# Key, query and value weights of the attention layer go to TensorE unsplit, in fp32

## The chip, the cores and the metric

The kernel runs on the 8 cores of one Trainium2 chip, one program per core with no traffic between them. The metric is the device time of the slowest core in microseconds (us). Before the change it is 625.31 us, the median of 3 runs (624.27 to 650.26).

## The reference, cut to what matters

One inference step of a decoder with one retention layer and one attention layer, each followed by a SwiGLU layer. All data is fp32. The part that the change touches is the projection of keys, values and queries at the start of the attention layer:

```python
def _shared_kv(x, pos, ln_kv, w_kv, k_norm):
    kv = _rms(x, ln_kv) @ w_kv                      # (L, 1024) @ (1024, 512)
    k = _rope(_rms(k, k_norm), pos)
def _window_layer(x, pos, kk, vv, mask, ln, w_q, q_norm, sink, w_o, banded):
    q = (_rms(x, ln) @ w_q).reshape(B, L, N_HEADS, HEAD_DIM)   # (L, 1024) @ (1024, 1024)
    q = _rope(_rms(q, q_norm), pos)
    o = _sink_attend(q, kk, vv, mask, sink.reshape(N_KV_HEADS, GROUP))
    return o.reshape(B, L, N_HEADS * HEAD_DIM) @ w_o
def _forward(...):
    x = x + retention_layer(x)[0]; x = x + _swiglu(x, ln_ffn[0], ...)
    k_new, v_new = _shared_kv(x, pos, ln_kv, w_kv, k_norm)
    x = x + _window_layer(x, ...); x = x + _swiglu(x, ln_ffn[1], ...)
```

The model width is 1024, the window 128, there are 16 query heads over 4 key heads of 64. Each core owns 64 tokens of the prompt and 4 tokens of one sample (N1 = 68 columns), and also computes keys and values of the 128 tokens before its own (NL = 196 columns).

## The kernel before, in words

All weights arrive as one stream of 216 chunks of 128 x 1024 fp32 (512 KB each), in the order in which TensorE uses them. SyncE issues the loads. From chunk 67 on there are ten raw slots, so the load of chunk i waits until chunk i - 10 has left its slot. A chunk leaves it by being split: ScalarE writes the high part (`split_hi`, a copy to fp32r, L601), then VectorE writes the low part (`split_lo`, raw minus high, L1411), which also frees the raw slot. There are eight split slots; the split of chunk n waits until TensorE has used chunk n - 8 (semaphore `used`). TensorE multiplies split operands: high by high, low by high, high by low. `three` does this with three matmuls (L951 to L953). `wide` does it with two (L958, L959; for the last tile L960 in place of L958), the first taking the high and low halves of 196 moving columns in one matmul of 392.

The chunks of the attention layer are 130 and 131 (keys), 132 to 139 (queries), 140 and 141 (values) and 142 to 149 (output projection). Then come 44 chunks of the last layer's first product (150 to 193) and 22 of its second (194 to 215).

The order on every engine is written out by hand. Both ScalarE and VectorE run splits of coming chunks between their other work: `ahead(c)` splits as far as `split_until` allows while chunk c is in use, and `split_before(c)` splits all chunks below c at that point of the program. An engine runs its instructions in order, so a split in front of another instruction delays it.

In the attention layer TensorE runs: keys (two chunks, 196 moving columns, weights stationary), the sums of squares, queries (the 68 activations stationary, 512 weight columns moving), with the sums for the key norm between the two halves, values (activations stationary, 68 and then 128 columns of them, 256 weight columns moving). During the values, at k = 6, it turns the first half of the queries to columns (`query_columns(0)`). After the values come two pairs of scores, a wait for the evacuated values (`v1_done`), matmuls that only keep the engine busy (`keep_warm`, L1203), `query_columns(1)`, more scores, the softmax with turns of the probabilities (`turn`), the attended values, and the output projection (`for k, half in ...`, chunks 142 to 149). Then each half of the result is added on VectorE (`x2_tok`), turned on TensorE (`turned_rows`, L1335), split, and the last layer starts.

ScalarE evacuates queries (`query_rows`, L817 and L601), takes roots, copies turned queries (`q_own`, `qs_rep`), evacuates `kout`, `v_own` and `v_halo` (the last two release `v1_done`), and computes the exponentials. VectorE norms and turns queries, takes the largest scores (`largest`), inverts the sums (`inverse_sums`), and splits the attended output (`o_lo`).

## Time and profile before

| what | value |
|---|---|
| the profiled execution's own time | 626.19 us |
| its span on the slowest core (core 0) | 624.6 us |
| spans of all cores | 614.7 to 624.6 us |
| PE busy | 588.5 us, 94% of the span |
| PE weight loads busy | 522.9 us, 84% |
| DVE busy | 460.1 us, 74% |
| ACT busy | 359.1 us, 57% |
| POOL busy | 128.8 us, 21% |
| chain that ended last: PE, DMA, DVE, ACT | 67%, 11%, 9%, 5% |

Times are microseconds from the first instruction. PE is TensorE, DVE VectorE, ACT ScalarE, POOL GpSimd, SP SyncE. A matmul record lasts from its start to a modelled end, and successive ones overlap, so the cost of a matmul in a row of them is the distance from start to start. The granted clock (PEclk) is 1.00 at 2.4 GHz and 0.50 at 1.2 GHz. Some matmul records can be missing. The keys, queries and values run from 460 to 486 us on core 0, the softmax to 507, the output projection to 521, and the last layer to the end.

### The profile page before, as it was taken

Reading aid. Unit: us, or ns where it says so; the run is one execution under the profiler, and the core shown is the slowest. Engines: PE = TensorE matmul, PEld = TensorE weight load, DVE = VectorE, ACT = ScalarE, POOL = GpSimd, SP = SyncE. Lnnn points to the kernel's source line nnn. Section 1 sums busy time; section 2 is a strip of 40 time slices with the busy share of each in tenths; the row PEclk is TensorE's granted clock in tenths of the full one; section 3 lists DMA queues with packets and bytes.
Section 4 is the critical chain, followed back from the end, with each engine's and each line's share of the span. In section 5 each row is a group of like instructions: output and inputs, shape, how many; then the busy total and the mean of one; then the engine's idle time right before and its main releaser. Section 6 shows DMA issues by size and latency. Waiting matters only on the chain.

```text
span 624.6 us, 11837 instructions; the slowest of 8 cores (614.7 to 624.6 us)
## 1 busy us (share of the span) xinstructions
PE 588.5 (94%) x3870; PEld 522.9 (84%) x3870; DVE 460.1 (74%) x679; ACT 359.1 (57%) x569; POOL 128.8 (21%) x141
## 2 busy tenths in 40 slices
PE   7779999999999999998899999999999889999896
PEld 6779998999999989997899999999996665566553
DVE  4578557677758776776889877767779667998784
ACT  5535134435544445555587766656565677987772
POOL 0063031402150222023434555421010100000000
PEclk9979999999999999997899999999999699999989
DMA  8975144553554162463899966737665357999992
GB/s 237 328 226 169 34 119 148 175 168 95 177 194 169 47 210 83 134 205 102 267 334 343 300 242 217 237 117 256 198 218 189 109 166 220 297 341 344 302 353 84
DMA packets 36739, 127.31 MB, mean 204 GB/s; under 512 B 4233, under 2 KB 6302, under 8 KB 36680
## 3 DMA queue, kind: packets, MB, share of 16 engines
q1 hardware_dynamic: 33056, 117.23, 57.9%
q0 software_dynamic: 2272, 8.23, 4.1%
q10 hardware_dynamic: 1352, 1.11, 0.7%
q8 instruction: 32, 0.52, 0.3%
q14 instruction: 27, 0.22, 0.1%
HBM read 123.77 MB, written 3.03 MB: 203 GB/s over the span
## 4 chain that ended last, share of the span: by engine, by line
PE 67%; DMA 11%; DVE 9%; issue 5%; ACT 5%; POOL 1%; SPq 0%; DVEq 0%; ACTq 0%; POOLq 0%
PE ps L958 23%; PE ps L959 12%; PE ps L951 6%; DMA raw<-in_w 6%; PE ps L953 6%; PE ps L952 6%; PE ps L960 3%; DMA row_raw<-in_xrow 2%; PE ps L992 2%; PE ps L993 2%; DVE w_lo L1411 2%; ACT w_hi L601 2%; DVE lo L1411 2%; DMA w_raw<-in_wr 2%; PE ps L1013 1%
## 5 line engine op out<-in xcount | busy, mean ns | idle before, releaser
L1411 DVE TENSOR_TENSOR w_lo<-w_raw,w_hi 128x1024 fp32r<-128x1024 f32 x82 | 104.5, 1278 | 24.3 <-ACT w_hi L601 23.9
L601 ACT ACTIVATE w_hi<-w_raw 128x1024 fp32r<-128x1024 f32 x83 | 87.0, 1054 | 32.1 <-PE ps L993 12.0
L1411 DVE TENSOR_TENSOR lo<-raw,hi 128x1024 fp32r<-128x1024 f32 x67 | 81.0, 1221 | 10.2 <-ACT hi L601 9.4
L601 ACT ACTIVATE hi<-raw 128x1024 fp32r<-128x1024 f32 x67 | 69.6, 1054 | 7.4 <-DMA raw<-in_w 4.6
L958 PE MATMUL ps<-x2g,hi 128*128 128x392 f32 x182 | 54.4, 361 | 0.0
L1411 DVE TENSOR_TENSOR w_lo<-raw,w_hi 128x1024 fp32r<-128x1024 f32 x38 | 45.8, 1221 | 7.3 <-ACT w_hi L601 7.0
L959 PE MATMUL ps<-x2g,lo 128*128 128x196 f32 x208 | 48.8, 255 | 0.0
L601 ACT ACTIVATE w_hi<-raw 128x1024 fp32r<-128x1024 f32 x38 | 39.4, 1052 | 6.8 <-DMA raw<-in_w 6.2
L958 PE MATMUL ps<-x2g,w_hi 128*128 128x392 f32 x126 | 39.0, 370 | 0.4 <-DVE x2g L1415 0.4
L959 PEld LDWEIGHTS ps<-x2g,lo 128*128 128x128 f32 x208 | 39.3, 190 | 0.0
L1411 DVE TENSOR_TENSOR lo<-w_raw,hi 128x1024 fp32r<-128x1024 f32 x28 | 33.7, 1223 | 7.4 <-ACT hi L601 7.0
L992 PE MATMUL ps<-xg,w_hi 128*128 128x256 f32 x128 | 34.6, 290 | 3.0 <-DVE w_lo L1411 3.0
L951 PE MATMUL ps<-S_hi,xr_hi 128*128 128x192 f32 (+1 forms) x128 | 36.6, 286 | 0.6 <-DVE S_lo L1411 0.4
L601 ACT ACTIVATE u_hl<-ps,gain 128x192 fp32r<-128x192 f32 (+1 forms) x32 | 14.2, 447 | 38.7 <-PE ps L953 38.7
L952 PE MATMUL ps<-S_lo,xr_hi 128*128 128x192 f32 (+1 forms) x128 | 36.2, 283 | 0.0
L953 PE MATMUL ps<-S_hi,xr_lo 128*128 128x192 f32 (+1 forms) x128 | 36.2, 283 | 0.0
L959 PE MATMUL ps<-x2g,w_lo 128*128 128x196 f32 x144 | 34.5, 258 | 0.2 <-DVE x2g L1415 0.2
L958 PEld LDWEIGHTS ps<-x2g,hi 128*128 128x128 f32 x182 | 34.3, 188 | 0.2 <-issue 0.2
L958 PE MATMUL ps<-xg,w_hi 128*128 128x392 f32 x112 | 33.9, 364 | 0.0
L993 PE MATMUL ps<-xg,w_hi 128*128 128x260 f32 x128 | 33.9, 287 | 0.0
L958 PE MATMUL ps<-hid,hi 128*128 128x392 f32 x107 | 31.9, 365 | 0.0
L468 POOL TENSOR_TENSOR hid<-hid_f,hid 128x196 fp32r<-128x196 f32 x22 | 30.0, 1364 | 9.0 <-ACT hid L601 9.0
(385 smaller groups left out, 1780.2 us busy)
## 6 DMA issues: line engine op xcount, KB each, us to landing
raw<-in_w SPq DMA_DIRECT2D x105, 512.0 KB, 7.4
w_raw<-in_wr SPq DMA_DIRECT2D x64, 512.0 KB, 3.8
w_raw<-in_w SPq DMA_DIRECT2D x47, 512.0 KB, 5.4
row_raw<-in_xrow SPq DMA_DIRECT2D x4, 512.0 KB, 11.3
s<-in_state POOLq DMA_DIRECT2D x4, 512.0 KB, 5.4
out_st_s<-s POOLq DMA_DIRECT2D x4, 512.0 KB, 5.0
dec<-in_dec POOLq DMA_DIRECT2D x4, 384.0 KB, 4.4
x_raw<-in_x SPq DMA_DIRECT2D x4, 320.0 KB, 7.8
```

The source lines that it names most:

```text
L468: tt = lambda out, a, b, op: G.tensor_tensor(out, a, b, op)
L601: copy = lambda out, src, **kw: S.activation(out, src, ACT.Copy, **kw)
L951: pe.matmul(out, w[0], x[0], start=start, stop=False)
L952: pe.matmul(out, w[0], x[1], start=False, stop=False)
L953: return pe.matmul(out, w[1], x[0], start=False, stop=stop)
L958: pe.matmul(out, w[0], x, start=first, stop=False)
L959: done = pe.matmul(out[:, 0, :], w[1], x[:, 0, :], start=False, stop=False)
L960: return pe.matmul(out, w[0], x, start=False, stop=True) if last else done
L992: pe.matmul(ps[:, 1, KA * x:KA * x + KA], w[wi], xg[:, xi, k, 0:KA], start=first, stop=end)
L993: last = pe.matmul(ps[:, 2 + x, 0:KB], w[wi], xg[:, xi, k, KA:NX], start=first, stop=end)
L1013: last = pe.matmul(ps[:, bank, 256 * (t % 2):256 * (t % 2) + NQ], k_t[:, b, x, cols], q_t[:, b, x, TD:NL], start=(x == 0), stop=(x == 1))
L1411: tt = lambda out, a, b, op: V.tensor_tensor(out, a, b, op)
```

## The change

The twelve chunks 130 to 141 are never split. TensorE takes them from the raw slots as fp32, and the activations that they meet (`hkv`, `hq`) are one fp32 tile each and no longer a high and a low one. Each pair of `wide` and each triple of `three` in these three projections becomes one fp32 matmul. The raw slot of such a chunk is freed by TensorE's use (`used`) and not by a split. Split slots are numbered over split chunks alone. The key result no longer comes in two halves of a PSUM bank, so its copy and add go, and VectorE reads it from PSUM in the multiplication by the norm. `split_before` calls in the attention layer are set anew: the output projection's chunks are split earlier. `keep_warm` uses fp32 matmuls of 98 columns in place of fp32r matmuls of 392.

```diff
+WHOLE_CHUNKS = tuple(range(N_K1, N_O1))
+SPLIT_CHUNKS = [c for c in range(N_ALL) if c not in WHOLE_CHUNKS]
...
-        hq = place("hq", [2, KT, N1], F32R)
-        hkv = place("hkv", [2, KT, NL], F32R, x2g_at)
+        hq = place("hq", [KT, N1])
+        hkv = place("hkv", [KT, NL], F32, x2g_at)
...
+        def raw_free(c):
+
+            return (used, c + 1) if c in WHOLE_CHUNKS else lo_ready(c)
...
-            while n < min(N_ALL, limit) and slot_free(n) <= c:
+            while n < min(N_ALL, limit) and slot_free(n) <= c and not c <= n - RAW2 < N_O1:
...
-                    sp.wait_ge(*lo_ready(i - RAW2))
+                    sp.wait_ge(*raw_free(i - RAW2))
...
+                if n in WHOLE_CHUNKS:
+                    return
...
-                copy(hkv[:, 0, m, :], x2[:, m, :], scale=g_col(G_KV, m)).then_inc(h_hi_done, 1)
+                copy(hkv[:, m, :], x2[:, m, :], scale=g_col(G_KV, m)).then_inc(h_done, 1)
...
-            for x in range(2):
-                act.wait_ge(used, N_K1 + x + 1)
-                copy(k1[:, x, :], halves(x, NL)[:, 1, :]).then_inc(k1_b, 1)
...
-            split_before(N_O1 + 1)
+            split_before(N_O1 + 2)
             query_root(0)
-            split_before(N_O1 + 2)
+            split_before(N_O1 + 4)
             query_rows(1)
             query_root(1)
             S.activation(table_warm, eps, ACT.Exp)
             query_columns(0)
-            split_before(N_O1 + 4)
+            split_before(N_O1 + 7)
...
-                    pe.wait_ge(h_lo_done, 2 * k + 1)
+                    pe.wait_ge(h_done, 2 * k + 1)
...
-                last = wide(halves(x, NL), tile(N_K1 + x, k), hkv[:, :, k, :], k == 0, k == KT - 1)
+                last = pe.matmul(ps[:, x, 0:NL], raw_of(N_K1 + x)[0][:, P * k:P * k + P], hkv[:, k, :], start=(k == 0), stop=(k == KT - 1))
...
-                    pe.matmul(halves(bank, NL), hkv[:, 0, 0, 0:P], hkv[:, :, 0, :], start=True, stop=True)
+                    pe.matmul(ps[:, bank, 0:NL // 2], some[:, 0:P], some[:, 0:NL // 2], start=True, stop=True)
...
-                        last = three(ps[0:N1, Q_BANKS[half], :], (hq[:, 0, k, :], hq[:, 1, k, :]), w, k == 0, k == KT - 1)
+                        last = pe.matmul(ps[0:N1, Q_BANKS[half], :], hq[:, k, :], w, start=(k == 0), stop=(k == KT - 1))
...
-                    last = three(ps[0:n, bank, 0:2 * P], (hkv[:, 0, k, cols], hkv[:, 1, k, cols]), w, k == 0, k == KT - 1)
+                    last = pe.matmul(ps[0:n, bank, 0:2 * P], hkv[:, k, cols], w, start=(k == 0), stop=(k == KT - 1))
...
-                dve.wait_ge(h_hi_done, 2 * m + 1)
-                stt(hkv[:, 1, m, :], x2[:, m, :], g_col(G_KV, m), hkv[:, 0, m, :].bitcast(F32), ALU.mult, ALU.subtract).then_inc(h_lo_done, 1)
-                dve.wait_ge(h_hi_done, 2 * m + 2)
-                stt(hq[:, 1, m, :], x2[:, m, 0:N1], g_col(G_ATT, m), hq[:, 0, m, :].bitcast(F32), ALU.mult, ALU.subtract).then_inc(h_lo_done, 1)
...
-            for x in range(2):
-                dve.wait_ge(k1_b, x + 1)
-                last = tt(k1[:, x, :], k1[:, x, :], halves(x, NL)[:, 0, :], ALU.add)
...
-            tt(k1[:, :, :], k1[:, :, :], over(rstd2[:, :], 2), ALU.mult).then_inc(k1_raw, 2)
+            dve.wait_ge(used, N_K1 + 2)
+            tt(k1[:, :, :], ps[:, 0:2, 0:NL], over(rstd2[:, :], 2), ALU.mult).then_inc(k1_raw, 2)
...
             turned_queries(0)
-            split_before(N_V1 + 2)
+            split_before(N_O1 + 2)
             normed_queries(0)
             summed_queries(1)
             turned_queries(1)
+            split_before(N_O1 + 5)
...
             inverse_sums(0)
-            split_before(N_O1 + 1)
+            split_before(N_O1 + 6)
             inverse_sums(1)
             largest(2)
-            split_before(N_O1 + 2)
             largest(3)
             inverse_sums(2)
             inverse_sums(3)
             largest(4)
-            split_before(N_O1 + 4)
+            split_before(N_O1 + 7)
             inverse_sums(4)
```

The change moves splits on ScalarE and VectorE. The first place is ScalarE around the end of the value projection, from the second root of the queries to the evacuation of the values (`hi` and `w_hi` are high parts, `raw` and `w_raw` the raw slots, `v_own` and `v_halo` the values). Before:

```order
L823 ACTIVATE small<-small,cst 68x8
L847 ACTIVATE small<-cst 128x1
L601 ACTIVATE q_own<-ps 128x2x128
L601 ACTIVATE qs_rep<-ps 128x2x8 x2
L601 ACTIVATE w_hi<-w_raw 128x1024 x2
L601 ACTIVATE kout<-ps 68x256
L601 ACTIVATE v_own<-ps,small 68x256
L601 ACTIVATE v_halo<-ps,small 128x256
```

And now:

```order
L833 ACTIVATE small<-small,cst 68x8
L857 ACTIVATE small<-cst 128x1
L612 ACTIVATE q_own<-ps 128x2x128
L612 ACTIVATE qs_rep<-ps 128x2x8 x2
L612 ACTIVATE hi_87<-w_raw 128x1024
L612 ACTIVATE hi_87<-raw_86 128x1024
L612 ACTIVATE w_hi<-raw_86 128x1024
L612 ACTIVATE kout<-ps 68x256
L612 ACTIVATE v_own<-ps,small 68x256
L612 ACTIVATE v_halo<-ps,small 128x256
```

Between the copies of turned queries and the values there were two splits (chunks 144 and 145), and there are now three (chunks 146, 147 and 148).

The second place is VectorE from the last of the largest scores to the addition of the first half of the output projection (`lo` and `w_lo` are low parts, `o_lo` the low part of the attended values). Before:

```order
L1762 TENSOR_SCALAR small<-small 128x2
L1411 TENSOR_TENSOR w_lo<-w_raw,w_hi 128x1024 x2
L1767 RECIPROCAL small<-small 128x2
L1411 TENSOR_TENSOR o_lo<-ps,o_hi 128x4x64
L1411 TENSOR_TENSOR o_lo<-ps,o_hi 128x4x4
L1411 TENSOR_TENSOR w_lo<-w_raw,w_hi 128x1024
L1411 TENSOR_TENSOR lo_88<-raw_86,hi_87 128x1024 x2
L1411 TENSOR_TENSOR o_lo<-ps,o_hi 128x4x64
L1411 TENSOR_TENSOR o_lo<-ps,o_hi 128x4x4
L1411 TENSOR_TENSOR lo_88<-raw_86,hi_87 128x1024 x3
L1411 TENSOR_TENSOR w_lo<-raw_86,w_hi 128x1024 x2
L1411 TENSOR_TENSOR x_tok<-x_tok,ps 68x512
```

And now:

```order
L1772 TENSOR_SCALAR small<-small 128x2
L1426 TENSOR_TENSOR w_lo<-raw_86,w_hi 128x1024
L1777 RECIPROCAL small<-small 128x2
L1426 TENSOR_TENSOR o_lo<-ps,o_hi 128x4x64
L1426 TENSOR_TENSOR o_lo<-ps,o_hi 128x4x4
L1426 TENSOR_TENSOR w_lo<-raw_86,w_hi 128x1024
L1426 TENSOR_TENSOR o_lo<-ps,o_hi 128x4x64
L1426 TENSOR_TENSOR o_lo<-ps,o_hi 128x4x4
L1426 TENSOR_TENSOR w_lo<-raw_86,w_hi 128x1024
L1426 TENSOR_TENSOR lo_88<-raw_86,hi_87 128x1024 x3
L1426 TENSOR_TENSOR x_tok<-x_tok,ps 68x512
```

Before the fifth inverse (L1767, now L1777) there were two splits and there is now one (chunk 148). From there to the addition to `x_tok` there were eight, and there are now five: one before the second `o_lo` and four behind it.

## Rows read from the trace of the kernel before

**Rows 1.** whole run: span and mean granted TensorE clock of each core

```profile
core 0: 624.6 us, clock 0.974
...
core 3: 614.7 us, clock 0.988
```

**Rows 2.** timeline of TensorE in the projections: start, duration, engine, line, operation, count

```profile
460.54 0.37 PE L958 MATMUL ps<-hkv,w_hi 128*128 128x392 f32 x1
...
461.99 0.37 PE L958 MATMUL ps<-hkv,w_hi 128*128 128x392 f32 x1
...
473.10 0.40 PE L951 MATMUL ps<-w_hi,hq 128*68 128x512 f32 x1
...
476.57 0.39 PE L951 MATMUL ps<-hi,hq 128*68 128x512 f32 x1
...
479.45 0.28 PE L951 MATMUL ps<-hi,hkv 128*128 128x256 f32 x1
...
480.86 0.28 PE L951 MATMUL ps<-hi,hkv 128*128 128x256 f32 x1
```

**Rows 3.** groups by line and form: busy us, mean ns | idle before; matmuls, then weight loads

```profile
L1013 PE MATMUL ps<-q_t,k_t 128*128 128x192 f32 x64 | 11.2, 329 | 0.3 <-issue 0.3
...
L1082 PE MATMUL ps<-s,qd 128*68 128x512 f32 x16 | 7.5, 592 | 0.0
...
L1013 PEld LDWEIGHTS ps<-q_t,k_t 128*128 128x128 f32 x64 | 10.4, 190 | 0.5 <-issue 0.5
...
L959 PEld LDWEIGHTS ps<-x2g,lo 128*128 128x128 f32 x208 | 39.3, 190 | 0.0
```

**Rows 4.** timeline of TensorE, core 0: where it waited, in brackets

```profile
478.37 0.31 PE L951 MATMUL ps<-hi,hkv 128*68 128x256 f32 x1 [0.25 <-DVE lo L1411]
...
482.43 0.30 PE L951 MATMUL ps<-hi,hkv 128*68 128x256 f32 x1 [1.06 <-DVE lo L1411]
...
486.32 1.17 PE L1250 MATMUL ps<-k,q_own 32*128 32x196 f32 x16 [0.39 <-ACT qs_rep L601]
...
489.19 1.60 PE L1203 MATMUL ps<-hkv 128*128 128x392 f32 x6 [1.70 <-ACT v_halo L601]
...
506.83 0.42 PE L951 MATMUL ps<-hi,o_hi 128*68 128x512 f32 x1 [0.49 <-DVE o_lo L1411]
...
519.86 0.43 PE L1335 MATMUL ps<-cst,x_tok 68*128 68x68 f32 x4 [1.02 <-DVE x_tok L1411]
```

**Rows 5.** timeline of ScalarE, core 0, around the end of the value projection

```profile
486.06 2.01 ACT L601 ACTIVATE w_hi<-w_raw 128x1024 fp32r<-128x1024 f32 x2
...
488.57 0.48 ACT L601 ACTIVATE v_halo<-ps,small 128x256 f32<-128x256 f32 x1
```

**Rows 6.** timeline of VectorE, core 0, before and in the output projection

```profile
502.29 2.36 DVE L1411 TENSOR_TENSOR w_lo<-w_raw,w_hi 128x1024 fp32r<-128x1024 f32 x2
...
504.56 0.16 DVE L1767 RECIPROCAL small<-small 128x2 f32<-128x2 f32 x1
...
519.03 0.68 DVE L1411 TENSOR_TENSOR x_tok<-x_tok,ps 68x512 f32<-68x512 f32 x1
```

**Rows 7.** core 0 by stretch: PE, PEld, DVE, ACT, POOL busy; PEclk, DMA share, GB/s

```profile
490.00:494.00 4.00, 4.00 (x23) 3.00 (x25) 2.46 (x6) 2.65 (x11) 1.09 (x3) 0.50 0.17 37
...
560.00:580.00 20.00, 20.00 (x92) 12.11 (x91) 17.69 (x20) 15.25 (x20) 0.00 (x0) 1.00 1.01 345
```

**Rows 8.** the same for core 3

```profile
490.00:494.00 4.00, 2.88 (x33) 2.12 (x26) 3.07 (x8) 3.19 (x12) 0.00 (x0) 1.00 0.55 163
```

**Rows 9.** timeline of TensorE, core 3: same two places as on core 0

```profile
485.95 1.31 PE L1203 MATMUL ps<-hkv 128*128 128x392 f32 x6 [1.70 <-ACT v_halo L601]
...
500.39 0.42 PE L951 MATMUL ps<-hi,o_hi 128*68 128x512 f32 x1 [0.50 <-DVE o_lo L1411]
```

**Rows 10.** SyncE's queue, core 0: the last weight loads issued

```profile
600.47 1.57 SPq L457 DMA_DIRECT2D w_raw<-in_w  x2
```

**Rows 11.** weight loads of core 0 from 455 us on: issue to landing

```profile
DMA to landing us min/median/max: 3.4/11.4/15.0
```

More of the change, by code:

```diff
@@ L388, in raw_of, with split_number @@
             return w_raw[:, slot, :], w_in[slot], 16 * (before + i // RAW2 + 1)
+        def split_number(c):
+            return c - sum(w < c for w in WHOLE_CHUNKS)
         def split_of(c):
@@ L393, in split_of @@
                 return w_hi[:, c % SPLIT, :], w_lo[:, c % SPLIT, :]
-            slot = (c - N_MORE) % SPLIT2
+            slot = (split_number(c) - N_MORE) % SPLIT2
             return (hi2[:, slot, :], lo2[:, slot, :]) if slot < MORE_SPLIT else (w_hi[:, slot - MORE_SPLIT, :], w_lo[:, slot - MORE_SPLIT, :])
@@ L405, in slot_free @@
                 return max(c - SPLIT + 1, 0)
-            if c < N_MORE + SPLIT2:
-                return 0 if c < N_MORE + MORE_SPLIT else N_MORE
-            return c - SPLIT2 + 1
+            i = split_number(c)
+            if i < N_MORE + SPLIT2:
+                return 0 if i < N_MORE + MORE_SPLIT else N_MORE
+            return SPLIT_CHUNKS[i - SPLIT2] + 1
         def split_until(c):
             n, limit = c + 1, c + SPLIT + max(c - N_MORE + 2, 0) // 2
-            while n < min(N_ALL, limit) and slot_free(n) <= c:
+            while n < min(N_ALL, limit) and slot_free(n) <= c and not c <= n - RAW2 < N_O1:
                 n += 1
@@ L898, in _ @@
             attended(0)
-            split_before(N_O1 + 7)
+            split_before(N_FIN1)
             turned(4)
@@ L967, in chunk_ready, with whole_ready @@
                 pe.wait_ge(*lo_ready(c))
+            def whole_ready(c):
+                pe.wait_ge(*raw_of(c)[1:])
             def queries(h, x):
@@ L1200, in keep_warm @@
             def keep_warm(bank, n):
+                some = hkv[:, :, :].rearrange("p k t -> p (k t)")
                 for _ in range(n):
-                    pe.matmul(halves(bank, NL), hkv[:, 0, 0, 0:P], hkv[:, :, 0, :], start=True, stop=True)
+                    pe.matmul(ps[:, bank, 0:NL // 2], some[:, 0:P], some[:, 0:NL // 2], start=True, stop=True)
             def key_sums():
@@ L1214, in query_rows @@
                     c = N_Q1 + 4 * half + n
-                    chunk_ready(c)
+                    whole_ready(c)
                     if half and n == 0:
@@ L1219, in query_rows @@
                         if half == 0:
-                            pe.wait_ge(h_lo_done, 2 * k + 2)
-                        w = tuple(part[:, 512 * (k % 2):512 * (k % 2) + 512] for part in split_of(c))
-                        last = three(ps[0:N1, Q_BANKS[half], :], (hq[:, 0, k, :], hq[:, 1, k, :]), w, k == 0, k == KT - 1)
+                            pe.wait_ge(h_done, 2 * k + 2)
+                        w = raw_of(c)[0][:, 512 * (k % 2):512 * (k % 2) + 512]
+                        last = pe.matmul(ps[0:N1, Q_BANKS[half], :], hq[:, k, :], w, start=(k == 0), stop=(k == KT - 1))
                     last.then_inc(used, 1)
@@ L1297, in _ @@
                 if k % 4 == 0:
-                    chunk_ready(c)
-                w = tuple(part[:, i:i + 2 * P] for part in split_of(c))
+                    whole_ready(c)
+                w = raw_of(c)[0][:, i:i + 2 * P]
                 for bank, n, cols in ((2, N1, slice(0, N1)), (3, HALO, slice(N1, NL))):
-                    last = three(ps[0:n, bank, 0:2 * P], (hkv[:, 0, k, cols], hkv[:, 1, k, cols]), w, k == 0, k == KT - 1)
+                    last = pe.matmul(ps[0:n, bank, 0:2 * P], hkv[:, k, cols], w, start=(k == 0), stop=(k == KT - 1))
                 if k % 4 == 3:
@@ L1790, in _ @@
                 if u == 0:
-                    split_before(N_O1 + 7)
+                    split_before(N_FIN1)
             split_before(N_FIN1 + 4)
```

14 lines of the change are left out of this document (7 added, 7 removed).

## The prediction

> **What bounds the kernel now.** I read the spans of the cores first [rows 1]: core 0 is the slowest with 624.6 us, and it is the core of all rows below unless another is named. Its profiled execution took 626.19 us, 0.88 above the median of 625.31. The changed stage starts at 460 us; ahead of it nothing that the change touches is waited for.
>
> Next the timeline of TensorE [rows 2]. In keys, queries and values it works without a break for most of the time: the distances from start to start are the cost. The waits in brackets [rows 4] are few: 0.25 and 1.06 us for the low parts of the value chunks, 0.39 for the turned queries, and then 1.70 for the evacuated values. After that the softmax is a chain of short steps between engines until the output projection starts at 506.83.
>
> The last layer is different. From 560 to 580 us the DMA share is 1.01 at 345 GB/s [rows 7], and the last two chunk loads are issued at 600.47 [rows 10]. A chunk can be loaded only when the tenth before it has been split, and that one only when TensorE has used the eighth before it, so the loads run at most 18 chunks ahead of TensorE. That holds after the change too, since no chunk near the last layer is whole. The stream of the last layer thus starts when the output projection lets it, and runs its length. I take it that a shift of the end of the output projection moves the end of the kernel one to one. The question is therefore by how much that point moves.
>
> **Matmuls, what they cost.** Before, from [rows 2]: a `wide` pair of the keys takes (461.99 - 460.54) / 5 = 0.290 us, a 512-column matmul of the queries (476.57 - 473.10) / 15 = 0.231, a 256-column one of the values (480.86 - 479.45) / 12 = 0.1175. With 16 pairs, 48 and 48 matmuls that is 4.6 + 11.1 + 5.6 = 21.4 us.
>
> After, each is an fp32 matmul. The trace has fp32 matmuls elsewhere, and each call is two records there [rows 3]: L1013 has 64 records for 32 calls. Four stretches of 16 records make 11.2 us, so the distance is (11.2 / 4 - 0.329) / 15 = 0.165 us for 192 columns. L1082 has four stretches of four: (7.5 / 4 - 0.592) / 3 = 0.428 us for 512 columns. On the line between them 196 columns cost 0.168 and 256 cost 0.218. The keys have 16 calls of two records, 5.4 us; the queries 16, 13.7 us; the values 16, 7.0 us. The sum is 26.1 us, **4.7 us more** than before. The clock is 2.4 GHz in all these rows.
>
> The bounds of this term: if a record cost no more than a 512-column fp32r one does (0.231, so 0.462 a call) the queries would take 7.4 us, and the three stages would be 6 us shorter than that sum; the row of L1082 speaks against it. From above, if the weight load of each record [rows 3] were not hidden, 48 records with 128 stationary columns (32 of the keys, 16 of the values) would each pay 0.19 us more, 9.1 us. The distance of 0.165 in L1013 is smaller than its load of 0.190 and its matmul of 0.329, so its loads are hidden, with the same 128 columns. I take 4.7.
>
> The loads deserve a closer look. An fp32 weight load (L1013) and an fp32r one (L959) both last 190 ns [rows 3]. The Trainium skill, page "TensorE: Matmul & The Clock Gate", section "Weight-path perf modes — Fast Weight Load (FWL) and DoubleRow", says that loads of 128 weights go faster unless the input is FP32. If fp32r counted as other than FP32 there, the change would lose a fast load; by the page's factor of four the 48 loads would then cost an estimated 6.8 us more. The two equal rows speak against that.
>
> **Waits that go.** The value chunks need no low part: 0.25 + 1.06 = 1.3 us. The whole chunks are requested early enough: the value chunks as soon as the keys are used, at about 466, and they are needed at about 481, against at most 15.0 us to landing [rows 11], which just fits. So the values end 4.7 - 1.3 = 3.4 us later. The wait of 0.39 for the turned queries goes as well, since ScalarE and VectorE no longer carry splits of the queries' chunks and have the first half ready early. The first scores start at 486.32 + 3.4 - 0.39 = 489.3 instead of 486.32 and end 1.17 later, at 490.5.
>
> **What is late next** is ScalarE. Its two splits at the end of the values last 2.01 us, so 0.95 each from start to start, and `v_halo` ends 3.0 us after they start, at 489.05 [rows 5]. Now there are three splits there, behind the copies of the turned queries. TensorE turns them at k = 6 of the values, with four calls of 0.44 still to come and a few transposes: at about 487.0. Copies end at 487.6, three splits at 490.5, and `kout`, `v_own` and `v_halo` take the same 1.0 as before: 491.5. TensorE's warm matmuls start there instead of at 489.19: **+2.3 us**. I take off 0.2 for a short wait of TensorE before the key sums, which goes too. VectorE must split 146 behind ScalarE's first of the three, then find the largest scores and norm the second queries; by its durations this ends within the warm matmuls, so the rest of the softmax moves by the same **2.1 us**.
>
> **What is given back.** Ahead of the fifth inverse VectorE had two splits, 502.29 to 504.56, and now has one [rows 6]. That frees 1.14 us, but TensorE's own warm matmuls end 0.49 before the output projection starts [rows 4], so only **0.45** comes back. In the output projection VectorE reaches the addition of the first half at 519.03 [rows 6], straight out of splits, and TensorE waits 1.02 for it [rows 4]. Behind the second `o_lo` it now has four splits instead of five, 1.14 us less, so the addition comes when its sum is ready, about when TensorE is two matmul triples from its end: **0.8** comes back. The splits and low parts that go from the stage before (460 us and earlier) lie beside a TensorE that is fully busy there: nothing.
>
> **The sum**: 2.1 - 0.45 - 0.8 = +0.85, on 626.19 gives 627.0 for such an execution, and 626.2 on the median.
>
> **Rivals.**
>
> *The clock stays up.* From 490 to 494 us core 0 has 0.50 of the clock, 1.2 GHz [rows 7], just after its 1.70 us wait; core 3 has 1.00 there [rows 8] after the same wait. From the warm matmuls to the output projection core 0 takes 506.83 - 489.19 = 17.64 us and core 3 500.39 - 485.95 = 14.44 [rows 4, 9]. The half clock costs 3.2 us. After the change the wait is 491.3 - 490.5, about 0.8 to 1.1 us, and no wait of 1.06 precedes it; waits of 1.02 and 1.06 elsewhere in [rows 4] are in stretches at full clock. So the dip may go on all cores: 626.2 - 3.2 = 623.0. Against it: one dipping core among eight is enough to keep the time. Chance 0.28.
>
> *Chunks come late.* The output projection's chunks 146 to 148 are requested only when TensorE has used query chunks 136 to 138, the last at about 479.5. With the 3.4 us of an unloaded load [rows 11] it lands at 483, long before ScalarE wants it at 489.5. With the median of 11.4 it lands at 490.9, and ScalarE, which runs in order, holds back `v_halo` by about 1.6 us; TensorE's wait grows beyond 1.70 and all cores dip. The time is 627.8 or, with a core that did not dip before now setting the end, up to 629. I say 628.5, slower than before. It decides from a landing time of 10 us. Chance 0.13.
>
> *The loads get ahead.* Chunks 152 to 157 are requested some 10 us earlier, in a stretch where the DMA share is 0.17 [rows 7]. If the last layer profits although the 18-chunk limit stands, up to three chunks at 512 KB / 345 GB/s = 1.5 us each come off: 626.2 - 4.5 = 621.7. Chance 0.08.
>
> *Weight loads are not hidden* or fp32 runs slower in these shapes: 626.2 + 9.1 = 635.3. Chance 0.04.
>
> **How the numbers follow.** The main case has the rest, 0.47, with a range of its own from 624.3 to 628.3. Predicted is 626.2. The 8-in-10 range takes in the dip that goes and the late chunks, and leaves out the weight loads and most of the prefetch: 621.8 to 629.3. A measurement of this kernel tells about 2%, 12.5 us, from no change. Below 612.8 none of the cases reaches, above 637.8 only a worse form of the last: faster 0.02, same 0.96, slower 0.02.
>
> **What would show it.** Right: queries at 0.86 us a call, values ending about 3.4 us later against the start of the keys; no bracket in the values; warm matmuls about 2 us later; the output projection's last wait near 0.2. Wrong: a distance between fp32 records far from these, ScalarE waiting for DMA at chunks 146 to 148, a granted clock of 1.00 on all cores in the softmax, or an end that does not move with the end of the output projection.

## The result

The changed kernel takes 627.51 us on the median of 15 runs (626.25 to 640.88), the kernel before 625.31. The ratio is 1.0043, with a 95% interval of 1.0029 to 1.0057: 2.7 us slower, between 1.8 and 3.6. By the bound of 2% that is no change. Run again beside the experiments, it gave 1.0035 (1.0019 to 1.0052). In some executions the cores of one die, or of both, run at a lower clock for long stretches and take longer: the medians and spreads of the times take these in, and the ratios and the four cores that are given of e2 below leave them out.

The spans and granted clocks of three cores of the changed kernel. They answer to [rows 1]:

```profile
core 0: 627.3 us, clock 0.968
...
core 3: 626.6 us, clock 0.968
...
core 7: 623.5 us, clock 0.979
```

TensorE's timeline on core 0 of the changed kernel answers to [rows 2] and [rows 4] (columns as there; successive records of one group stand in one row):

```profile
461.02 2.49 PE L1205 MATMUL ps<-hkv,raw 128*128 128x196 f32 x14
...
467.17 3.60 PE L1237 MATMUL ps<-raw,hq 128*68 128x512 f32 x8
...
481.57 5.34 PE L1316 MATMUL ps<-raw,hkv 128*68 128x256 f32 x24
...
487.00 1.89 PE L1316 MATMUL ps<-raw,hkv 128*68 128x256 f32 x8
488.73 0.38 PE L1252 MATMUL ps<-cst,k 128*68 128x128 f32 x2
489.04 0.47 PE L1265 MATMUL ps<-k,q_own 32*128 32x196 f32 x4
...
491.75 2.77 PE L1218 MATMUL ps<-hkv 128*128 128x98 f32 x12 [1.75 <-ACT v_halo L612]
...
505.46 2.46 PE L1218 MATMUL ps<-hkv 128*128 128x98 f32 x10
...
512.02 0.42 PE L961 MATMUL ps<-w_hi,o_hi 128*68 128x512 f32 x1
...
524.30 0.44 PE L1350 MATMUL ps<-cst,x_tok 68*128 68x68 f32 x4 [0.24 <-DVE x_tok L1426]
```

There is no bracket from the keys to the first scores any more, and the last wait of the output projection fell from 1.02 to 0.24. The wait for `v_halo` is still there, 1.75 after 1.70.

The stages by core, from starts in the timelines (us; K is the first key matmul, W the first warm matmul, O the first matmul of the output projection, L the first of the last layer):

| stretch | before | changed |
|---|---|---|
| K to first query matmul | 5.42 | 6.15 |
| queries to first value matmul | 12.76 | 14.40 |
| values to first scores | 7.95 | 7.47 |
| first scores to W | 2.87 | 2.71 |
| K to W, all cores | 29.00 | 30.73 |
| W to O, least and most of eight cores | 14.44 to 18.02 | 14.43 to 20.27 |
| O to `x_tok` | 13.03 | 12.28 |
| K to L, mean of eight cores | 60.2 | 63.1 (62.0 in the second profile) |

Up to W, and from O to L, all cores agree within 0.1 us. The stretch between differs by core, and TensorE's clock is what differs. The same stretch, W to O, by windows (bounds, length, busy us of the engines with instruction counts, granted clock, DMA share, GB/s): of before on core 0 and on core 3,

```profile
489.19:506.83 17.64, 15.76 (x118) 12.32 (x119) 10.96 (x25) 10.99 (x42) 1.91 (x4) 0.71 0.30 99
485.95:500.39 14.44, 11.26 (x118) 9.07 (x119) 10.84 (x25) 11.12 (x42) 1.90 (x4) 1.00 0.40 131
```

and of the changed kernel on core 0 and on core 7.

```profile
491.75:512.02 20.27, 19.63 (x138) 16.58 (x139) 9.18 (x25) 11.32 (x41) 1.90 (x4) 0.58 0.58 209
492.58:507.01 14.43, 12.04 (x138) 10.27 (x139) 8.98 (x25) 11.43 (x41) 1.90 (x4) 1.00 0.79 293
```

A core that keeps its clock takes the same 14.44 and 14.43 us. The slowest core is not set by this stretch alone: the first key matmul, ahead of all that changed, comes between 456.6 and 461.9 us on the eight cores. A core that falls to 1.2 GHz lost 1.1 to 3.6 us before and loses 4.2 to 5.9 now (over both profiles), since it stays there longer: on core 0 of the changed kernel the clock is 0.50 in each slice of 2 us from 492 to 508.

### The profile page after: what moved, and what is told of

Same layout as the page of the kernel before. It is cut to its first block, busy times and chain, and to the rows that moved or that the text cites. A ratio compares the mean times of both kernels' runs of the same rounds, so it can differ in the third digit from the quotient of the medians.

```text
span 627.3 us, 11714 instructions; the slowest of 8 cores (620.0 to 627.3 us)
## 1 busy us (share of the span) xinstructions
PE 597.5 (95%) x3858; PEld 527.4 (84%) x3858; DVE 438.9 (70%) x649; ACT 347.5 (55%) x555; POOL 129.3 (21%) x141
## 3 DMA queue, kind: packets, MB, share of 16 engines
q10 hardware_dynamic: 1352, 1.11, 0.7%
## 4 chain that ended last, share of the span: by engine, by line
PE 71%; DMA 10%; DVE 6%; ACT 5%; issue 4%; POOL 1%; SPq 1%; DVEq 0%; ACTq 0%; POOLq 0%
PE ps L968 22%; PE ps L969 12%; PE ps L961 6%; PE ps L963 6%; PE ps L962 6%; DMA raw<-in_w 4%; PE ps L970 3%; DMA row_raw<-in_xrow 3%; PE ps L1006 2%; PE ps L1237 2%; PE ps L1007 2%; DVE w_lo L1426 2%; DMA w_raw<-in_w 2%; PE ps L1218 1%; ACT w_hi L612 1%
## 5 line engine op out<-in xcount | busy, mean ns | idle before, releaser
L1426 DVE TENSOR_TENSOR lo<-raw,hi 128x1024 fp32r<-128x1024 f32 x61 | 73.6, 1221 | 11.1 <-ACT hi L612 10.7
L612 ACT ACTIVATE hi<-raw 128x1024 fp32r<-128x1024 f32 x61 | 63.4, 1055 | 7.9 <-DMA raw<-in_w 7.8
L1426 DVE TENSOR_TENSOR w_lo<-raw,w_hi 128x1024 fp32r<-128x1024 f32 x35 | 42.5, 1223 | 9.3 <-ACT w_hi L612 8.8
L612 ACT ACTIVATE w_hi<-raw 128x1024 fp32r<-128x1024 f32 x35 | 36.5, 1053 | 3.7 <-DMA raw<-in_w 3.6
L1426 DVE TENSOR_TENSOR lo<-w_raw,hi 128x1024 fp32r<-128x1024 f32 x25 | 30.1, 1223 | 9.4 <-ACT hi L612 8.7
```

The lines of the kernel that those rows point to most:

```text
L612: copy = lambda out, src, **kw: S.activation(out, src, ACT.Copy, **kw)
L1426: tt = lambda out, a, b, op: V.tensor_tensor(out, a, b, op)
```

## The experiments

Twelve kernels were run, each beside the kernel before on the same chip; four chips were used. In this table "fell" counts the cores whose granted clock in the profile fell below 1.00 between W and O. The count is of one execution each, and the changed kernel gave 7 in one and 5 in another (a2).

| kernel | warm matmuls | ratio to before (95%) | K to W | W to O | K to L, mean | fell |
|---|---|---|---|---|---|---|
| before | fp32r, 392 | 1 | 29.0 | 14.4 to 18.0 | 60.2 | 7 |
| e4 | fp32, 98 | 1.0085 (1.0064 to 1.0106) | 29.0 | 18.8 to 21.7 | 64.4 | 8 |
| e10 | fp32, 392 | 0.9988 (0.9973 to 1.0004) | 29.0 | 14.7 to 16.3 | 59.5 | 6 |
| changed | fp32, 98 | 1.0043 (1.0029 to 1.0057) | 30.7 | 14.4 to 20.3 | 63.1 | 7 |
| a2, changed again | fp32, 98 | 1.0035 (1.0019 to 1.0052) | 30.7 | 14.4 to 20.3 | 62.0 | 5 |
| e1 | fp32r, 392 | 1.0001 (0.9984 to 1.0017) | 30.7 | 14.3 to 18.2 | 60.1 | 3 |
| e9 | fp32r, 98 | 1.0100 (1.0075 to 1.0125) | 30.7 | 19.5 to 20.5 | 66.4 | 8 |
| e8 | fp32, 392 | 0.9975 (0.9959 to 0.9992) | 30.7 | 14.3 to 14.4 | 59.0 | 0 |
| e2, splits later | fp32, 98 | 1.0073 (1.0057 to 1.0088) | 29.4 | 17.5 to 19.9 | 62.5 | 4 of 4 |
| e3, splits later | fp32r, 392 | 1.0037 (1.0021 to 1.0053) | 29.4 | 18.3 to 19.6 | 62.7 | 8 |
| e6, splits spread | fp32r, 392 | 1.0015 (1.0005 to 1.0026) | 29.5 | 15.3 to 19.0 | 59.9 | 3 |
| e11, all moves | fp32, 392 | 0.9998 (0.9982 to 1.0013) | 29.5 | 15.4 to 16.8 | 59.2 | 2 |
| e5, queries split | fp32, 98 | 1.0091 (1.0058 to 1.0124) | 28.2 to 30.6 | 20.2 to 22.1 | 64.6 | 8 |
| e12, queries split | fp32, 392 | 1.0028 (1.0013 to 1.0042) | 28.2 to 30.2 | 15.4 to 20.8 | 59.9 | 5 |

For e2 the cores 0, 1, 6 and 7 are given. The ratios of e2 and e4 rest on four executions each, that of e5 on five.

### The form of the warm matmuls, in the changed kernel

The first theory (A) was a term that the forecast had left out: `keep_warm` in fp32 with 98 columns. e1 puts the old form back, on a copy of two tiles of the layer's input.

```diff
+        warm = place("warm", [2, NL], F32R)
...
+            copy(warm[:, :, :], x2[:, 0:2, :])
...
-                some = hkv[:, :, :].rearrange("p k t -> p (k t)")
-                    pe.matmul(ps[:, bank, 0:NL // 2], some[:, 0:P], some[:, 0:NL // 2], start=True, stop=True)
+                    pe.matmul(halves(bank, NL), warm[:, 0, 0:P], warm[:, :, :], start=True, stop=True)
```

> The changed kernel, but the matmuls that keep the clock up in the softmax (`keep_warm`) are fp32r with 392 columns again, on a copy of two halves of the layer's input, instead of fp32 with 98 columns. Theory A (these matmuls are the term that the forecast left out: six calls take 1.56 us instead of 1.33 at full clock, 2.77 instead of 1.6 to 2.2 at half clock, and the half clock lasts longer after them): from the first of them to the output projection the cores that dip fall from 18.8 to 20.3 us to 17.6 to 18, a core at full clock from 14.43 to about 13.9; the time falls from 627.5 to about 626 (1.001 to 1.002 of before). Theory B (what costs is the 1.75 us wait for the evacuated values, and the clock falls because of it whatever the matmuls are): first matmul of this kind still 30.7 us after the start of the keys, the distance to the output projection stays near 18.8 on dipping cores, the time is within 0.5 us of 627.5. Theory C (fp32 matmuls of keys, queries and values alone): no change.

The time is 1.0001 of before: the whole excess is gone. TensorE on core 0:

```profile
492.80 1.30 PE L1219 MATMUL ps<-warm 128*128 128x392 f32 x6 [1.74 <-ACT v_halo L613]
494.37 0.78 PE L1219 MATMUL ps<-warm 128*128 128x392 f32 x3
```

The wait ahead is the same 1.74, yet five of eight cores keep their clock in this profile. Theory B, by which that wait sets the clock whatever the matmuls are, does not fit.

### The same term alone, in the kernel before

e4 is the kernel before with one edit.

```diff
+                some = hkv[:, 0, :, :].rearrange("p k t -> p (k t)").bitcast(F32)
...
-                    pe.matmul(halves(bank, NL), hkv[:, 0, 0, 0:P], hkv[:, :, 0, :], start=True, stop=True)
+                    pe.matmul(ps[:, bank, 0:NL // 2], some[:, 0:P], some[:, 0:NL // 2], start=True, stop=True)
```

> The kernel before with one thing changed: its `keep_warm` matmuls are fp32 with 98 columns (on the bits of the high halves), as in the changed kernel. Nothing else of the change is in it. Theory A: this alone costs 1 to 1.5 us, 626.3 to 626.8, the distance from the first of them to the output projection grows by 0.5 us on cores at full clock and by 1 to 2.5 us on cores that dip. Theory B: under 0.5 us, since the wait ahead of them (1.70) is the same. Theory C: no change.

It costs 0.85%, 5.3 us, four times what theory A had priced. All eight cores fall, core 0 for most of the stretch:

```profile
488.46 2.55 PE L1204 MATMUL ps<-hkv 128*128 128x98 f32 x12 [1.70 <-ACT v_halo L601]
```

The window from W to O of the same core (columns as above):

```profile
488.46:508.56 20.10, 19.39 (x139) 16.22 (x139) 11.01 (x25) 11.15 (x42) 1.90 (x4) 0.58 0.33 105
```

The term is shown, then, in both kernels: 5.3 us in the old one, and in the new one 2.6 (1.0043 against 1.0001) or, with the changed kernel's second ratio of 1.0035, 2.1. The rest of the change saves 4.2 thousandths of the time when the warm matmuls are poor (1.0043 against 1.0085), and nothing when they are as they were (1.0001).

### Type or width

Before and the changed kernel differ in both, so two more forms were run: e8 (fp32, 392 columns, a third as many calls)

```diff
-                for _ in range(n):
-                    pe.matmul(ps[:, bank, 0:NL // 2], some[:, 0:P], some[:, 0:NL // 2], start=True, stop=True)
+                for _ in range((n + 1) // 3):
+                    pe.matmul(ps[:, bank, 0:2 * NL], some[:, 0:P], some[:, 0:2 * NL], start=True, stop=True)
```

> The changed kernel, its warm matmuls still fp32, but with 392 columns and a third as many calls (2, 1, 2 and 2 instead of 6, 3, 5 and 6), which is about the same time at full clock: a call of two records with 392 columns is worked out at 0.66 us, so 1.3 us for six. It asks what about them counts. Theory A1 (the short form with 98 columns and a weight load for each record counts): the result is that of the fp32r form, 626.5, and most cores keep their clock. Theory A2 (fp32 counts, whatever the width): the result is that of the changed kernel, 629, and most cores fall to half clock.

and e9 (fp32r, 98 columns, twice as many calls). The rest of e9 is as e1, and the edit is shown against e1.

```diff
-                for _ in range(n):
-                    pe.matmul(halves(bank, NL), warm[:, 0, 0:P], warm[:, :, :], start=True, stop=True)
+                for _ in range(2 * n):
+                    pe.matmul(ps[:, bank, 0:NL // 2], warm[:, 0, 0:P], warm[:, 0, 0:NL // 2], start=True, stop=True)
```

> The changed kernel with its warm matmuls in fp32r but as narrow as the changed kernel has them: 98 columns, and as many records as fp32 has (two calls for each). Three forms have run in this place so far: fp32r with 392 columns 1.0001, fp32 with 98 columns 1.0035 to 1.0043, fp32 with 392 columns 0.9975. Theory A1 (the width decides: a short matmul with a weight load for each keeps the clock worse, whatever its type): clock at half speed on as many cores as in the changed kernel or more, 1.003 to 1.006. Theory A2 (the type decides and the two combine): as fp32r with 392 columns or better, 1.000.

e8 has the lowest ratio of the study, 0.9975, and no core falls between W and O. e9 has the highest, 1.0100, and all fall. TensorE's timeline in e8, core 0,

```profile
491.23 1.55 PE L1218 MATMUL ps<-hkv 128*128 128x392 f32 x4 [1.75 <-ACT v_halo L612]
492.87 0.87 PE L1218 MATMUL ps<-hkv 128*128 128x392 f32 x2
```

and its window from W to O:

```profile
491.23:505.56 14.33, 12.19 (x112) 8.03 (x113) 8.98 (x25) 11.34 (x41) 1.89 (x4) 1.00 0.79 263
```

TensorE's timeline in e9, core 0,

```profile
490.19 1.51 PE L1219 MATMUL ps<-warm 128*128 128x98 f32 x12 [1.74 <-ACT v_halo L613]
```

and the window:

```profile
490.19:510.29 20.10, 19.17 (x138) 16.14 (x139) 10.04 (x26) 11.54 (x41) 1.90 (x4) 0.56 0.55 188
```

The first groups of the four forms last 1.30 (e1), 1.51 (e9), 1.55 (the changed kernel on core 7) and 1.55 us (e8), behind the same wait. All warm matmuls together from 488 to 512 us, on core 7, which kept its clock in all three, in the changed kernel, in e1 and in e8 (groups by line and form: busy us, mean ns):

```profile
L1218 PE MATMUL ps<-hkv 128*128 128x98 f32 x40 | 5.3, 281 | 1.7 <-ACT v_halo L612 1.7
L1219 PE MATMUL ps<-warm 128*128 128x392 f32 x20 | 4.6, 357 | 1.7 <-ACT v_halo L613 1.7
L1218 PE MATMUL ps<-hkv 128*128 128x392 f32 x14 | 5.6, 516 | 1.7 <-ACT v_halo L612 1.7
```

The clocks of all executions behind the ratios say the same as the counts of cores. The mean granted clock of the whole kernel is 0.984 in e8 and 0.978 in the changed kernel, both times; 0.967 in e9 and 0.979 in e1; 0.970 in e4 and 0.978 to 0.979 in the kernel before. Between e1 and the changed kernel alone it hardly differs.

Theory A1 held: at either type the narrow form, with its more numerous records and weight loads, is slower and has the lower clock, and fp32 is not what hurts. At 98 columns fp32 is even clearly better than fp32r, 1.0043 against 1.0100. At 392 columns it is 0.9975 against 1.0001, but those two intervals touch, and e8's warm matmuls last 5.6 us in all against e1's 4.6, so there the type is not shown to be the cause. The Trainium skill, page "TensorE: Matmul & The Clock Gate", section "What's actually happening", says that the gate follows how busy TensorE has recently been. The rows here neither confirm nor refute that: on cores at full clock TensorE's records cover 12.04 of 14.43 us in the changed kernel (core 7) and 12.19 of 14.33 in e8 (core 0), nearly the same, while most cores of the one kernel fall and none of the other.

The partner of e8, the kernel before with the same form, is e10 (the edit of e4, with the loop of e8).

> The kernel before, whose warm matmuls alone are fp32 with 392 columns and a third as many calls (2, 1, 2, 2). It is the partner of the changed kernel with the same warm matmuls (0.9975 of before, all eight cores at full clock, 14.33 us from them to the output projection): between these two no core's clock differs, so what is left is the change itself. Theory D (the forecast's sum holds at full clock: +1.73 to the warm matmuls, -0.75 in the output projection, nothing else, so about +0.85 us): all cores keep their clock, 14.4 to 14.6 us from the warm matmuls to the output projection, and the time is 0.9962 of before, 1.3 thousandths below its partner. Theory E (the change frees something the sum lacks, the loads of the last layer above all): the time is at or above its partner's 0.9975. Rival: the form does not carry over, since a wait of 1.06 stands in the values here, and some cores fall to half clock: 1.000.

Its ratio is 0.9988; theory D had wanted 0.9962. Six of its cores still fall, for a shorter time (W to O 16.1 to 16.3 us); the two that don't fall take 14.68. Against this partner e8 is not shown to lose or to win, since the two intervals overlap.

### The wait for `v_halo` and ScalarE's splits

The forecast made these splits the main term. e2 puts ScalarE's three splits behind its probabilities, and VectorE's splits of 146 and 147 behind the maxima; e3 does so with e1's warm matmuls. ScalarE's part of the edit:

```diff
             query_columns(0)
-            split_before(N_O1 + 7)
+            split_before(N_O1 + 4)
             act.wait_ge(kout_mm, 1)
...
             probabilities(1)
+            split_before(N_O1 + 7)
```

> The changed kernel, but ScalarE's three splits of the chunks 146 to 148 stand behind its scaled probabilities of the second unit instead of ahead of `kout`, `v_own` and `v_halo`, and VectorE's 146 and 147 stand behind the maxima. Theory B (ScalarE's order sets the wait of 1.75 us and that wait lets the clock fall): the wait shrinks to under 0.3 us, the warm matmuls start about 1.5 us earlier (29.2 us after the keys), the granted clock stays at 2.4 GHz on most cores, so the distance to the output projection goes from 18.8 to about 14.5 to 15.5 with up to 1 us given back where the three splits now delay the turned probabilities; the time falls to 622 to 624. Theory A (the fp32 warm matmuls keep too little activity, wait or no wait): the clock falls all the same, only 1.5 us is gained, 626. Theory C: no change beyond the 1.5 us.

> The changed kernel with both edits: warm matmuls in fp32r with 392 columns, and ScalarE's three splits behind the probabilities. Theory A (the warm matmuls' form decides about the clock and is the whole excess): the warm matmuls start 29.4 us after the keys (1.3 earlier than without the second edit, as the run with the second edit alone had), the output projection 14.3 to 15.3 us later on most cores, the time about 625.3 (0.998 of before). Theory B (a wait ahead of them makes the clock fall): since the wait of 1.74 is gone, no core dips at all, the time is 622 to 624 (0.994 to 0.997). Rival to both: the three splits stand where ScalarE has only 1.0 us of idle time at full clock, so the turned probabilities come 1.8 us late and take back the 1.3: 626.5 or more.

The warm matmuls do start 1.3 us earlier, but nothing is gained: 1.0073 and 1.0037. TensorE's timeline on core 0 of e3:

```profile
489.36 1.30 PE L1220 MATMUL ps<-warm 128*128 128x392 f32 x6 [0.45 <-ACT v_halo L613]
491.77 0.44 PE L1248 MATMUL ps<-cst,q_rot 68*128 68x68 f32 x4 [1.11 <-DVE q_rot L1428]
...
498.94 0.42 PE L1295 MATMUL ps<-pT,v_own 68*64 68x128 f32 x3 [2.20 <-ACT pT L613]
```

The wait of 1.74 became one of 0.45, one of 1.11 for the second queries' norm and one of 2.20 for the turned probabilities, which the moved splits hold back, as the rival of e3's expectation had it. All eight cores fall. Theory B's claim that no core falls without the long wait is refuted; why more cores fall than in e1 is not settled, since three waits changed at once.

e6 spreads the splits over ScalarE's gaps, and keeps e1's warm matmuls. e11 has e8's, and moves the second norm ahead of VectorE's splits as well. ScalarE's part, the same in both, against the changed kernel:

```diff
             query_rows(1)
+            split_before(N_O1 + 5)
             query_root(1)
             S.activation(table_warm, eps, ACT.Exp)
+            split_before(N_O1 + 6)
             query_columns(0)
-            split_before(N_O1 + 7)
             act.wait_ge(kout_mm, 1)
...
             probabilities(1)
+            split_before(N_O1 + 7)
```

> As the run with both edits, but ScalarE's three splits are spread over three gaps of its own: 146 behind the rows of the second half of the queries (it is idle 1.2 us there), 147 ahead of the turned queries (idle 1.06), 148 behind the probabilities (idle 1.0). Theory A: the warm matmuls start 29.4 us after the keys, the output projection 14.3 us after them on cores that keep their clock, nothing is taken back: 624.5 to 625.3 (0.997 to 0.998 of before). Rival: chunk 146 lands too late for its new place and holds back the second half of the queries: TensorE waits for the turned queries, the start of the warm matmuls is no earlier, 626.5.

> The changed kernel with warm matmuls in fp32 of 392 columns (0.9975 alone), ScalarE's three splits spread over its gaps, and on VectorE the norm of the second queries ahead of the splits 144 and 145 instead of behind the first maxima. The earlier run with the spread splits alone (fp32r, 392 columns) started the warm matmuls 1.2 us earlier (29.52 after the keys) but gave 1.0 back at once: TensorE waited 1.01 us for the second queries' norm, and on full-clock cores the output projection came 15.3 to 15.4 us after the warm matmuls instead of 14.3. Theory H (that norm is what comes next, and the clock holds with the wide form whatever the waits): the wait of 1.01 goes, the distance is 14.3 to 14.5 on all cores, the sum of both 43.9 instead of 45.1, so the time is 0.9955 to 0.996 of before. Rival (the chain from maxima to exponentials to turned probabilities is the bound, not the turned queries): the wait moves on to the turned probabilities, the sum stays at 44.8 to 45.1, the time at 0.997 to 0.998. Second rival: since some core's clock falls anywhere the waits are spread, 1.000.

e6 gave 1.0015: the cores that keep their clock gain 1.2 us up to W and lose 1.0 to 1.1 behind it, by a wait of 1.01 for `q_rot`. e11 took that wait away and gave 0.9998, no better. ScalarE's timeline on core 5 of e11:

```profile
486.78 0.46 ACT L612 ACTIVATE v_halo<-ps,small 128x256 f32<-128x256 f32 x1
488.53 0.46 ACT L868 ACTIVATE S<-S,small 128x197 f32<-128x197 f32 x1 [1.29 <-DVE small L1775]
...
492.01 1.50 ACT L612 ACTIVATE S<-S,small 128x196 f32<-128x196 f32 x4
493.41 1.04 ACT L612 ACTIVATE w_hi<-raw 128x1024 fp32r<-128x1024 f32 x1
494.36 0.63 ACT L612 ACTIVATE pT<-ps 68x256 f32<-68x256 f32 x2
```

ScalarE is early with `v_halo` and then waits 1.29 for VectorE's maxima, and its last split stands between the probabilities and their turned form. From K to L a core at full clock takes 29.5 + 15.4 + 12.3 + 1.7 = 58.9 us, against 59.0 in e8. So `v_halo` is not the only wait that ends late: the chain of maxima, exponentials and turned probabilities ends just as late. The first rival of that expectation held in its mechanism and its sum (29.54 + 15.44 = 44.98), and two cores fell besides; the time came out at the second rival's 1.000.

### The query chunks split again

e5 is the changed kernel with queries as before, e12 the same with e8's warm matmuls.

```diff
-WHOLE_CHUNKS = tuple(range(N_K1, N_O1))
+WHOLE_CHUNKS = tuple(range(N_K1, N_Q1)) + tuple(range(N_V1, N_O1))
...
-                        last = pe.matmul(ps[0:N1, Q_BANKS[half], :], hq[:, k, :], w, start=(k == 0), stop=(k == KT - 1))
+                        last = three(ps[0:N1, Q_BANKS[half], :], (hq[:, 0, k, :], hq[:, 1, k, :]), w, k == 0, k == KT - 1)
```

> The changed kernel, but the query chunks (and the columns they meet) are split in two again, as before; keys and values stay whole. Theory C (the price of the fp32 matmuls is as computed, and counts in full): from the first query matmul to the first value matmul 12.5 to 12.8 us instead of 14.40, the turned queries are late again (0.2 to 0.4 us), the warm matmuls start 29.3 us after the keys instead of 30.7, the time is 626.0. Rival (ScalarE and VectorE carry the freed splits again and set the start of the warm matmuls): the queries are shorter but the wait ahead of the warm matmuls grows by as much, and the time stays at 627.5. Theories A and B say nothing else of it.

> The changed kernel with the query chunks split again (keys and values whole), and with the warm matmuls in fp32 of 392 columns, a third as many calls. The earlier run with split queries (1.0091) had up to 3.8 us from the first scores to the warm matmuls on three cores and half clock on all. Theory D: with the clock kept, the queries cost 11.9 us instead of 14.4, but ScalarE and VectorE carry eight more splits and the chunks come later: 0.996 to 0.998, no better than the whole queries' 0.9975 by more than 1 us. Theory F (the whole queries are what costs: their 2.5 us on TensorE count in full): 0.9935 to 0.995. Theory G (whole chunks earn time by coming out of the way of the splits and the loads): 1.000 or more.

Both are slower than their partner with whole queries, 1.0091 against 1.0043 and 1.0028 against 0.9975. TensorE's part is shorter, 11.89 us against 14.40, and the best cores of e12 need only 28.24 + 15.43 + 12.26 + 1.67 = 57.6 us from K to L, 1.4 less than e8. But on others ScalarE now waits longer for chunks to land, and W comes later. The timelines of ScalarE and then of TensorE on core 2 of e12:

```profile
478.30 1.06 ACT L612 ACTIVATE hi<-w_raw 128x1024 fp32r<-128x1024 f32 x1 [1.26 <-DMA w_raw<-in_w]
480.63 1.06 ACT L612 ACTIVATE hi<-w_raw 128x1024 fp32r<-128x1024 f32 x1 [1.27 <-DMA w_raw<-in_w]
```

```profile
486.10 1.17 PE L1265 MATMUL ps<-k,q_own 32*128 32x196 f32 x16 [0.99 <-ACT qs_rep L612]
489.91 2.95 PE L1218 MATMUL ps<-hkv 128*128 128x392 f32 x4 [2.65 <-ACT v_halo L612]
```

The wait ahead of the warm matmuls grows from 1.9 to 2.65 there and W, counted from K, moves from 28.24 to 30.25 us. The clock falls on five cores, and the slowest core sets the time. Which cores fall does not follow that wait: core 3 falls behind 1.90 (W to O 19.61) and core 4 does not behind 2.53 (15.43). Theory F fell, and the time is theory G's: the fp32 price of the queries is real on TensorE, but it does not count in full. With the queries' chunks whole ScalarE waits for chunks in the same place too, up to 1.21 us in a2 and 0.53 in e8, but K to W is 30.73 on every core of both. The longest of them, in ScalarE's timeline of a2, core 0:

```profile
476.70 1.06 ACT L612 ACTIVATE hi<-raw 128x1024 fp32r<-128x1024 f32 x1 [1.21 <-DMA raw<-in_w]
```

How much of e12's loss is the late chunks and how much the clock is not separated.

### The changed kernel beside them

a2 is the changed kernel itself on the chip of e3, e6 and e8.

> The changed kernel once more, on the same chip as the kernels beside it, so that they can be compared with it and not with the kernel before alone. All theories: ratio to before 1.0043 as before (1.003 to 1.006); the clock at half speed on most cores from the first warm matmuls on, 18.7 to 20.3 us from them to the output projection there, 14.4 on a core that keeps its clock.

It gave 1.0035, and five cores fell for about as long as before.

## Why the prediction was right or wrong

The forecast was 626.2 us with 621.8 to 629.3. 627.51 lies within, and "no change by 2%" held. The shift was forecast at +0.85 us and is +2.7. The mechanism is right only in part: the sum lacked a term, and that the rest of it comes out is luck, since two of its terms were off and cancelled.

**Matmuls.** The fp32 records cost what was worked out. By groups of line and form in the changed kernel, core 0, the matmuls and one group of weight loads:

```profile
L1237 PE MATMUL ps<-raw,hq 128*68 128x512 f32 x20 | 8.9, 592 | 0.0
L1205 PE MATMUL ps<-hkv,raw 128*128 128x196 f32 x32 | 5.6, 329 | 0.0
...
L1316 PE MATMUL ps<-raw,hkv 128*128 128x256 f32 x16 | 4.8, 379 | 0.0
```

```profile
L1205 PEld LDWEIGHTS ps<-hkv,raw 128*128 128x128 f32 x32 | 5.2, 190 | 0.1
```

Fourteen records of the keys last 2.49 us, so (2.49 - 0.329) / 13 = 0.166 each against 0.168, eight of the queries (3.60 - 0.592) / 7 = 0.430 against 0.428, and 24 of the values (5.34 - 0.379) / 23 = 0.216 against 0.218. The loads last 190 ns and are hidden, as [rows 3] had them, and the rival of unhidden loads did not come. The factor of four behind the forecast's estimate of 6.8 us stands in the Trainium skill, page "TensorE: Matmul & The Clock Gate", section "Weight-path perf modes — Fast Weight Load (FWL) and DoubleRow", as a theoretical one for fp8, so that figure was no price for fp32r; nothing in the sum hung on it. The keys grew by 0.73 against 0.74.

**Waits that go.** The brackets of 0.25, 1.06 and 0.39 went. But against the start of the keys the last value matmul came 2.25 us later (27.49 after 25.24), not 3.4, and the first scores 1.9, not 3.0. The cost before was undercounted: each wait costs more than its bracket. Around the one of 1.06 the neighbouring starts are 1.34 apart, 0.16 more than the bracket and one matmul:

```profile
481.09 0.28 PE L953 MATMUL ps<-hi,hkv 128*128 128x256 f32 x1
482.43 0.30 PE L951 MATMUL ps<-hi,hkv 128*68 128x256 f32 x1 [1.06 <-DVE lo L1411]
```

Twice, behind fp32 sums, the first fp32r matmul of the queries took 0.37 us to the next start instead of 0.23. And the wait of 0.21 for the key squares went; the forecast took 0.2 off for it, but only at the warm matmuls. Together that is the 1.1 us.

**What is late next.** ScalarE's three splits stand there as foreseen, each 0.95 from the last, and on no core of the changed kernel does one of them wait for its chunk. ScalarE on core 0:

```profile
487.54 0.25 ACT L612 ACTIVATE qs_rep<-ps 128x16 f32<-128x16 f32 x2
487.67 1.07 ACT L612 ACTIVATE hi<-w_raw 128x1024 fp32r<-128x1024 f32 x1
488.61 1.07 ACT L612 ACTIVATE hi<-raw 128x1024 fp32r<-128x1024 f32 x1
489.56 1.07 ACT L612 ACTIVATE w_hi<-raw 128x1024 fp32r<-128x1024 f32 x1
490.51 0.38 ACT L612 ACTIVATE kout<-ps 68x256 f32<-68x256 f32 x1
...
491.13 0.48 ACT L612 ACTIVATE v_halo<-ps,small 128x256 f32<-128x256 f32 x1
```

The warm matmuls start 1.73 us later, where 2.1 was forecast. TensorE's wait ahead of them was forecast at 0.8 to 1.1 and is 1.75: the scores came 1.1 us earlier than forecast, and `v_halo` only 0.4. e6 and e11 show that this release is not the sole bound, which the forecast took it for.

**What is given back.** The 0.8 of the output projection came as 0.75. The 0.45 ahead of it did not: a core at full clock takes 14.43 from W to O where it took 14.44. With the old warm matmuls (e1) it takes 14.30, so 0.14 comes back. The warm groups of six calls last 1.55 instead of 1.30.

**The sum.** Where the clock is out of play it comes out, by cancelling errors. e1's cores at full clock against core 3 of before give +1.75 up to W, -0.14 to O and -0.76 behind it: 58.96 against 58.11 us, +0.85, the forecast's sum, though two of its terms were off, by 0.35 and 0.3, and cancelled. Over all executions behind the ratios e1's spans are on the mean of the cores 0.7 us above those of the kernel before beside it (621.8 against 621.1), and the changed kernel's 1.6 in its second run (623.2 against 621.7). That the slowest core of e1 shows nothing of the 0.7 lies within its interval.

**The end moves one to one.** It does: over 108 core profiles (all eight cores of every kernel, and four of e2), L varies with the kernels from 519.0 to 525.8 us on the mean, and the distance from L to the end has a slope of 0.01 against it.

**The step that failed** is the one that was costed at nothing: `keep_warm` in another form. The change names it, and the sum had no line for it. It is the whole loss in the slowest core's time (e1: 1.0001), and 5.3 us alone in the kernel before (e4). From W to O core 0 was forecast at 17.64 - 0.45 = 17.2 us and took 20.27. The rival on the clock had the right place and the wrong cause. It took the wait ahead of W to decide and foresaw a gain of 3.2 us. The cores fell further instead, by up to 5.9 us. Its gain is there once the form is wide: e8 has all eight cores at full clock from W to O behind the same wait. The late chunks did not come: the chunks that ScalarE waits for on some cores (0.76 us on core 7, up to 1.21 in a2) are earlier ones than 146 to 148, and W did not move. No loads got ahead: from L to the end is 101.1 us on the mean (101.8 in a2) after 101.5.

## What to carry to other kernels

A dummy matmul that keeps a clock up is a part of the kernel's timing: when a change touches its type, width or count, cost it and test it by itself, at equal duration, and look at the granted clock of every core. Here the narrow ones were worse in each of the three comparisons within one type (e4 and e10, changed and e8, e9 and e1), but wide ones were no guarantee: seven cores of the kernel before fell with them. A wait that is moved off one engine's order often reappears on the chain beside it (`v_halo`, then the second norm, then the maxima), so compare stage lengths on a core at full clock before counting it as gained.

## What the hardware showed that was not expected

- With about equal time spent (5.3 and 5.6 us on a core at full clock), fp32 warm matmuls of 98 columns let 5 and 7 of eight cores fall to 1.2 GHz in two profiles, and fp32 ones of 392 columns none (e8). At 98 columns fp32 did better than fp32r by 5.7 thousandths of the time.
- The same form in another kernel does not do the same: with fp32 of 392 columns six cores of the kernel before still fell (e10; mean clock over all executions 0.982 against e8's 0.984).
- Shortening the wait ahead of the warm matmuls from 1.74 to 0.45 us went with more cores at 1.2 GHz, eight instead of three (e3 against e1; mean clock 0.975 against 0.979), with two other waits changed. What decides there is open.
- Two waits of TensorE in the kernel before (brackets of 1.06 and 0.25) cost 0.16 and 0.17 us beyond their brackets.
